# Two transformer blocks on one core: staged gated tiles, output products on other banks, four modulation chunks moved to the second feed-forward, and the opening in column halves

## The edit

- The gated tiles 0 to 3 are split early into a buffer of their own (`STAGE`, in space of `SEL`), ahead of the last tile, and the first output products of both feed-forwards read them there. The wait for the last gated tile moves to the third chunk of output weights. These products write banks 4 to 7 first and banks 0 to 3 second.
- The four modulation chunks of the mixer move to the second feed-forward, two at its first and two at its last pair.
- The opening computes scale and shift in halves of 512 columns (`vector(g)`, `ada_rows`, `ada_sums`). Four of the eight chunks are loaded ahead of the first feed-forward's first two chunks and four behind them. The first pair of the feed-forward is a function of its own (`first_pair`), in which products of the first four tiles stand between the rows of the second half. VectorE copies the transposed input out of PSUM in place of ScalarE.

```diff
+LATE_HERE = 2
...
+        STAGE = [SEL[:, h:h + 2].rearrange("p t d -> p (t d)").rearrange("p (k s) -> p k s", k=4) for h in (0, 2)]
...
+        def out_first(name):
+            return 4 if name in ("ffn0_out", "ffn1_out") else 0
+        def norm_sums(i):
+            return bank[0 if i == 2 else 4]
...
-            return first[f"ffn{i}"] + (2 * c if i else (0 if c == 0 else 5 + 4 * (c - 1)))
+            if i:
+                return first["ffn1"] + 2 * c + (LATE_HERE if c else 0)
+            return first["ffn0"] + (0 if c == 0 else 9 + 4 * (c - 1))
...
-        ada_first = tuple(range(ADA_FIRST))
+        ada_first = tuple(a if a < 4 else a + 2 for a in range(ADA_FIRST))
...
-                    stream_a.append((flat(A["w_ada"], 2 * (a % 4), 2, D * (1 - a // 4), D), 2, D, "ada_mm", a + 1))
+                    stream_a.append((flat(A["w_ada"], 4 * (a % 2), 4, D * (1 - a // 2 % 2) + 512 * (a // 4), 512), 4, 512,
+                                     "ada_mm", a + 1))
...
-        ada_chunks(ADA_FIRST)
+        ada_chunks(4)
+        def ada_at(c):
+            return ffn_at(0, c) + (2 if c else 6)
         def ffn_stream(i):
             first[f"ffn{i}"] = len(stream_a)
             w = A[f"w_ffn{i + 1}_in"]
@@ -410,19 +428,18 @@
                 stream_a.append((tall(w, 256 * c, 256), KT, 256, "ffn_a", FT * i + 2 * c + 2))
                 stream_a.append((tall(w, FF + 256 * c, 256), KT, 256, "ffn_b", FT * i + 2 * c + 2))
                 if i == 0:
-                    ada_chunks(3 if c in (0, 10) else 2)
+                    ada_chunks({0: 7, 10: 3}.get(c, 2))
+                elif c in (0, 10):
+                    ada_chunks(LATE_HERE)
...
-            if 2 <= c < 2 + ADA_ALL - ADA_FFN:
-                ada_mix[ADA_FFN + c - 2] = len(stream_a)
-                ada_chunks(1)
...
+            def first_high(i, part):
+                which, n = splits[i]
+                landed(act, which, n)
+                C = slice(CHUNK // 2 * part, CHUNK // 2 * part + CHUNK // 2)
+                made = A_(high(i)[0][:, C], ring[:, slots[which][n], C], ACT.Copy)
+                if part == 0:
+                    st.did(made)
+                else:
+                    made.then_inc(sem("w_high"), 1)
+            def first_norm():
+                act.wait_ge(sem("pool_step"), 4)
+                st.wait()
+                A_(small[:, 56:57], epsc[:, 0:1], ACT.Sqrt)
+                A_(small[:, 48:52], small[:, 60:64], ACT.Sqrt, scale=1.0 / D, bias=epsc[:, 0:1]).then_inc(sem("root"), 1)
+                def row(g):
+                    act.wait_ge(sem("ada_mm"), 2 * g + 2)
+                    if g >= 2:
+                        act.wait_ge(sem("ada_sum"), g - 1)
+                    evac(AROW[:, g % 2], bank[4 + g % 2][:], "ada_row")
+                def tile(k):
+                    act.wait_ge(sem("normed"), k + 1)
+                    A_(UP[0][:, k], U[:, k], ACT.Identity, bias=mod[:, k:k + 1]).then_inc(sem("t_high"), 1)
+                row(1)
+                first_high(0, 0)
+                act.wait_ge(sem("ada_mod"), 4)
+                tile(0)
+                tile(1)
+                first_high(1, 0)
+                tile(2)
+                tile(3)
+                first_high(0, 1)
+                first_high(1, 1)
+                row(2)
+                row(3)
+                act.wait_ge(sem("ada_mod"), ADA_FIRST)
+                for k in range(4, KT):
+                    tile(k)
...
-                for j in range(20, 22):
-                    tile(j, j)
+                tile(20, 20)
+                act.wait_ge(sem("t_low"), tiles_at[f"ffn{i}"] + KT)
+                for k in range(4):
+                    act.wait_ge(sem("ffn_g"), base + k + 1)
+                    tile_high(STAGE[0][:, k], G[:, k])
+                tile(21, 21)
                 def ready(k):
                     act.wait_ge(sem("ffn_g"), base + k + 1)
-                    if k == 0:
+                    if k == 4:
                         act.wait_ge(sem("ffn_b"), base + FT)
-                out_high(f"ffn{i}_out", FT, lambda k: G[:, k], UP, ready, 1 + 2 * i)
+                out_high(f"ffn{i}_out", FT, lambda k: G[:, k], UP, ready, 1 + 2 * i, True)
...
-                        ada(ffn_at(0, c) + 2 + m, now, a, 0 if it is None else it * 32)
+                        ada(ada_at(c) + m, now, a, 0 if it is None else it * 32)
+                def late_ada(c):
+                    for m in range(LATE_HERE):
+                        a = ADA_FFN + (LATE_HERE if c else 0) + m
+                        ada(ffn_at(1, c) + 2 + m, a, a)
...
+                        if c == 10 and s == 0:
+                            for k in range(4):
+                                tile_low(tiles_at[f"ffn{i}_out"] + k, STAGE, k, G[:, k])
+                            if i:
+                                late_ada(c)
+                        if c == 0 and s == 1 and i:
+                            late_ada(c)
...
-            nc.vector.tensor_copy(CZ[:, :, 0:1], csil[:].unsqueeze(2)).then_inc(sem("ada_cz"), 1)
-            def vector(v):
-                if v == 0:
-                    dve.wait_ge(sem("ada_mm"), 4)
-                    for h in range(2):
-                        nc.vector.tensor_copy(AROW[:, h], bank[4 + h][:]).then_inc(sem("ada_row"), 1)
-                dve.wait_ge(sem("ada_sum"), v + 1)
-                c = KT * (1 - v)
-                TTn(mod[:, c:c + KT], bank[7][:, 16 * v:16 * v + KT], par[:, PC["b_ada"] + c:PC["b_ada"] + c + KT], ALU.add)\
-                    .then_inc(sem("ada_mod"), 4)
-            dve.wait_ge(sem("keep"), 16)
-            roots(0)
-            vector(0)
-            dve.wait_ge(sem("ada_mod"), 4)
-            modulated_gains(0)
-            dve.wait_ge(sem("rstd"), 1)
-            st.wait()
-            for k in range(KT):
+            nc.vector.tensor_copy(CZ[:, :, 0:1], csil[:].unsqueeze(2)).then_inc(sem("opening"), 1)
+            def vector(g):
+                dve.wait_ge(sem("ada_sum"), g + 1)
+                c = KT * (1 - g % 2) + 4 * (g // 2)
+                TTn(mod[:, c:c + 4], bank[7][:, 4 * g:4 * g + 4], par[:, PC["b_ada"] + c:PC["b_ada"] + c + 4], ALU.add)\
+                    .then_inc(sem("ada_mod"), 2)
+                dve.wait_ge(sem("ada_mod"), 2 * g + 2)
+                if g % 2 == 0:
+                    C = slice(2 * g, 2 * g + 4)
+                    seq(STT(out=gains[:, C], in0=mod[:, c:c + 4], scalar=1.0, in1=par[:, PC["g_ffn1"] + 2 * g:PC["g_ffn1"] + 2 * g + 4],
+                            op0=ALU.add, op1=ALU.mult))
+            def first_low(i, part):
+                dve.wait_ge(*((sem("act_step"), TT + i + 1), (sem("w_high"), i + 1))[part])
+                n = slots["a"][splits[i][1]]
+                C = slice(CHUNK // 2 * part, CHUNK // 2 * part + CHUNK // 2)
+                TTn(ring_low[:, n, C], ring[:, n, C], high(i)[0][:, C].bitcast(F32), ALU.subtract)\
+                    .then_inc(sem(("opening", "w_low")[part]), 1)
+            def normed(k):
                 STT(out=U[:, k], in0=H[:, k], scalar=gains[:, k:k + 1], in1=bank[6][:],
                     op0=ALU.mult, op1=ALU.mult).then_inc(sem("normed"), 1)
-            vector(1)
-            weights_low(0)
-            dve.wait_ge(sem("ada_mod"), ADA_FIRST)
-            for k in range(KT):
+            def rest_of(k):
                 dve.wait_ge(sem("t_high"), tiles_at["ffn0"] + k + 1)
                 STT(out=UP[1][:, k], in0=U[:, k], scalar=mod[:, k:k + 1], in1=UP[0][:, k].bitcast(F32),
                     op0=ALU.add, op1=ALU.subtract).then_inc(sem("t_low"), 1)
-            weights_low(1)
+            dve.wait_ge(sem("ada_mm"), 2)
+            nc.vector.tensor_copy(AROW[:, 0], bank[4][:]).then_inc(sem("ada_row"), 1)
+            vector(0)
+            for k in range(KT):
+                dve.wait_ge(sem("x_tp"), k + 1)
+                nc.vector.tensor_copy(H[:, k], bank[k % 4][:]).then_inc(sem("x_h"), 1)
+                if k == 6:
+                    dve.wait_ge(sem("keep"), 16)
+                    roots(0)
+            dve.wait_ge(sem("x_h"), KT)
+            dve.wait_ge(sem("rstd"), 1)
+            normed(0)
+            vector(1)
+            first_low(0, 0)
+            rest_of(0)
+            normed(1)
+            rest_of(1)
+            normed(2)
+            first_low(1, 0)
+            rest_of(2)
+            normed(3)
+            rest_of(3)
+            first_low(0, 1)
+            first_low(1, 1)
+            vector(2)
+            for k in range(4, KT):
+                normed(k)
+            vector(3)
+            for k in range(4, KT):
+                rest_of(k)
...
-                if r % 2 == 0 and r // 2 < ADA_ALL - ADA_FFN:
-                    a = ADA_FFN + r // 2
-                    ada(ada_mix[a], a, a, buf=AC_MIX)
...
             def ada_rows(a):
                 landed(pe, "a", ada_first[a])
-                if a == 4:
-                    pe.wait_ge(sem("ada_row"), 2)
+                if a >= 4:
```

(127 more changed lines are left out.)

2 lines of the change are left out of this document (removed).

## The program it belongs to

```python
mod = cond @ w_ada[l] + b_ada[l]                     # 1024 x 9216 weights
sh1, sc1, gt1, sh2, sc2, gt2, sh3, sc3, gt3 = split(mod, 9)
u = modulate(rmsnorm(h, g_norm_ffn1[l]), sh1, sc1)   # x * (1 + scale) + shift
h = h + 0.5 * gt1 * swiglu(u, w_ffn1_in[l], w_ffn1_out[l])
u = modulate(rmsnorm(h, g_norm_mix[l]), sh2, sc2)
h = h + gt2 * token_mixing(u, ...)
u = modulate(rmsnorm(h, g_norm_ffn2[l]), sh3, sc3)
h = h + 0.5 * gt3 * swiglu(u, w_ffn2_in[l], w_ffn2_out[l])
def swiglu(u, w_in, w_out):
    a, b = split(u @ w_in, 2)                        # 1024 x 5632
    return (silu(a) * b) @ w_out                     # 2816 x 1024
```

## Baseline

| | |
|---|---|
| time, median of 3 runs | 2680.35 us (2680.21 to 2680.53) |
| profiled execution, span | 2683.6 us |
| PE busy | 2431.7 us (91%) |
| DVE busy | 1355.6 us (51%) |
| ACT busy | 860.8 us (32%) |
| DMA | 591.62 MB, mean 220 GB/s |

### Profiler output for the unedited kernel

The page is one execution under the profiler, slowest core; times in us unless marked ns, Lnnn a source line. Parts: engine busy times, 40 slices in busy tenths (PEclk is TensorE's granted clock), DMA queues, the critical chain, the costliest instruction groups (busy, mean ns, idle before and its releaser), DMA issues.

```text
span 2683.6 us, 38180 instructions
## 1 busy us (share of the span) xinstructions
PE 2431.7 (91%) x14539; PEld 1782.6 (66%) x14540; DVE 1355.6 (51%) x2767; ACT 860.8 (32%) x1484; POOL 214.5 (8%) x168
## 2 busy tenths in 40 slices
PE   6999999999999999999888888789989988888787
PEld 4888788777678888788755544447765765545454
DVE  5666645733442224543664344436965575344445
ACT  3222344656232224322321121114367331121122
POOL 0000002000000000000011111110036001111110
PEclk9999999999999999999989998899999999989899
DMA  8656432411232223223379999996220449999987
GB/s 280 213 192 198 150 102 73 141 47 64 100 105 94 94 101 101 97 79 113 154 306 422 422 422 422 422 412 230 66 108 9 150 183 419 422 422 422 422 335 307
DMA packets 201771, 591.62 MB, mean 220 GB/s; under 512 B 10512, under 2 KB 126432, under 8 KB 152784
## 3 DMA queue, kind: packets, MB, share of 16 engines
q1 hardware_dynamic: 198496, 575.47, 55.7%
q0 software_dynamic: 2896, 14.47, 1.7%
q10 hardware_dynamic: 288, 0.43, 0.1%
HBM read 588.17 MB, written 7.41 MB: 222 GB/s over the span
## 4 chain that ended last, share of the span: by engine, by line
PE 65%; DMA 22%; DVE 6%; ACT 3%; issue 3%; SPq 1%; POOL 1%; DVEq 0%; ACTq 0%; POOLq 0%
PE bank L2156 39%; DMA arena<-in_exp_w 19%; PE bank L2524 7%; PE bank L2248 4%; PE bank L2547 1%; DVE ring_low L1335 1%; SPq L598 1%; PE bank L2412 1%; PE bank L2335 1%; PE bank L2565 1%; PE bank L2759 1%; DMA ring<-in_exp_w 1%; PE bank L2728 1%; PE bank L2493 1%; PE bank L2494 1%
## 5 line engine op out<-in xcount | busy, mean ns | idle before, releaser
L2156 PE MATMUL bank<-parts 128*128 128x512 f32 x2624 | 816.7, 393 | 15.9 <-DVE parts L1341 6.5
L2156 PEld LDWEIGHTS bank<-parts 128*128 128x128 f32 x2624 | 495.0, 189 | 120.9 <-DVE arena L1402 7.3
L2156 PE MATMUL bank<-parts,ring_low 128*128 128x512 f32 x1312 | 513.5, 391 | 0.0
L2524 PE MATMUL bank<-ring,arena 128*32 128x256 f32 x2112 | 305.2, 449 | 83.4 <-DMA arena<-in_exp_w 83.4
L1335 DVE TENSOR_TENSOR ring_low<-ring,parts 128x2048 fp32r<-128x2048 f32 x109 | 245.3, 2253 | 192.3 <-ACT parts L827 183.3
L2524 PE MATMUL bank<-arena 128*32 128x256 f32 x2112 | 305.4, 449 | 31.9 <-issue 25.1
L2156 PEld LDWEIGHTS bank<-parts,ring_low 128*128 128x128 f32 x1312 | 248.2, 189 | 52.2
L827 ACT ACTIVATE parts<-ring 128x2048 fp32r<-128x2048 f32 x109 | 204.4, 1879 | 243.5 <-DMA ring<-in_w_ffn_in 112.7
L754 POOL COPY arena<-U 128x2048 f32<-128x2048 f32 x60 | 112.5, 1905 | 1769.1 <-PE bank L2524 1053.1
L2524 PEld LDWEIGHTS bank<-ring,arena 128*32 128x32 f32 x2112 | 142.2, 124 | 157.5 <-issue 134.1
L2524 PEld LDWEIGHTS bank<-arena 128*32 128x32 f32 x2112 | 145.6, 124 | 82.0 <-issue 49.2
(11 more groups left out here) (378 smaller groups left out, 3535.6 us busy)
## 6 DMA issues: line engine op xcount, KB each, us to landing
ring<-in_exp_w SPq DMA_DIRECT2D x188, 1024.0 KB, 18.8
arena<-in_exp_w SPq DMA_DIRECT2D x132, 1024.0 KB, 18.6
U<-in_exp_w SPq DMA_DIRECT2D x60, 1024.0 KB, 23.2
ring<-in_w_ffn_in SPq DMA_DIRECT2D x44, 1024.0 KB, 7.7
ring<-in_w_ada SPq DMA_DIRECT2D x36, 1024.0 KB, 5.5
ring<-in_w_ffn_out SPq DMA_DIRECT2D x20, 1024.0 KB, 5.1
ring<-in_w_in SPq DMA_DIRECT2D x18, 1024.0 KB, 5.1
ring<-in_conv_w_in SPq DMA_DIRECT2D x12, 1024.0 KB, 5.2
```

Of the source, the lines that this page charges most:

```text
L2156: i = mm(o, a[:, cols[0], cols[1]], b, start=first_ and n == 0, stop=last_ and n == 2)
L2524: x = mm(bank[p][lanes_at:lanes_at + LANES, 0:2 * P].rearrange("p (w n) -> p w n", w=2), XW[:, k, LANES * (2 * p + e):LANES * (2 * p + e) ...
```

## A guess before measuring

TensorE was taken to set the pace in both feed-forwards, so only its own waits count. From 2680.35 us, less 15 gained, plus 32 lost, the forecast was 2697 us, range 2686 to 2706, slower with 0.88.

## Timing with the edit

The edit cost 0.55% of the run time.

| | before | after |
|---|---|---|
| time, median | 2680.44 us (2680.21 to 2684.93, 4 runs) | 2696.64 us (2694.87 to 2698.30, 4 runs) |
| ratio, 95% interval | | 1.0055 [1.0041, 1.0069] |
| profiled execution, span | 2683.6 us | 2693.0 us |
| PE / DVE / ACT busy | 2431.7 / 1355.6 / 860.8 us | 2426.8 / 1358.7 / 857.4 us |
| DMA | 591.62 MB | 591.62 MB |

The change makes the kernel slower by 0.55%, about 15 us. The work is the same: the bytes are equal and TensorE is busy 5 us less. What grew is idle time. (Executions of one kernel differ by up to 4.7 us here, so the spans of two single executions are not subtracted; stages are compared by their starts.)

A forecast was written before the change was run, and what follows sets the result against it.

The forecast's parts named there:

- Nothing of the second pair is requested until the first has ended, and the chunk lands 19 us later: First feed-forward's opening: modulation chunks queue ahead of pair two's loads; its needed chunk comes fourth, about 19 us after pair one.
- The router's small loads share that time: After the first pair: the router's small loads start on the same semaphore as the four chunks; no separate size given.
- Rounding, rest and gate add 5 us: Second pair's first chunk, once landed: rounding, rest and the gate that waits for them add 5 us.
- Two modulation chunks on VectorE cost another 6 to 7 us of wait: Second pair's second chunk: VectorE first does two modulation chunks, 4.8 us each, costing another 6 to 7 us of wait.
- 2 us for the low clock: TensorE's products after the long pause run at low clock, adding 2 us.
- The first pair ends at 63 us: First feed-forward's opening: products start near 30 us, so the first pair ends at 63 us instead of 66.9 us.
- Three waits go, 11.2 us: TensorE's waits removed: two ahead of the feed-forwards' output products, 6.5 us together, and one in the mixer, 4.7 us.
- Later pairs can't give it back: Later pairs of the first feed-forward: bounded by TensorE, they can't recover the 32 us lost.
- 15 us of gain: Whole kernel: the three removed waits and the earlier end of the first pair together gain 15 us.
- 32 of loss: Around the second pair: late chunk, its preparation, VectorE's modulation chunks and the low clock together lose 32 us.
- The rival: Second pair's loads: the queue stall is absent or hidden and gains stand alone at 2665 us; faster was given 0.07.

## Afterwards

### Why the prediction was right, and where two of its terms were off

The main cause of the slowdown is the order of loads behind the new opening. The first pair's two weight chunks now sit in ring slots whose next users are modulation chunks, and SyncE, which issues in order, waits there for the first pair to end, while the second pair's chunks, whose slots are free from 39 and 44 us on, stand behind. TensorE then idles for 24.5 us where it went on without a pause before. With the old opening put back, and all else as changed, the kernel took 2669.4 us, 0.47% less than before; with the new opening it takes 0.55% more. With only the second pair's two loads issued ahead of the three that block them, it took 2687.0 us (ratio to before 1.0018); with VectorE also making the second pair's rests ahead of its modulation chunks, 2674.9 us (0.9971).

Point by point:

- *Nothing of the second pair is requested until the first has ended, and the chunk lands 19 us later.* Right: 19.5 us from that end to the start of its rounding. With only these two loads issued ahead, the wait fell from 24.5 to 12.2 us. The 19 us were no direct reading: in the kernel before, four chunks took 21.9 us (61.46 to 83.34), the first of them alone, since its load waited only for `ffn_a`, which then came at 61.46 us, 5.4 us ahead of the pair's end, and the other three from 66.90 us on. By the Trainium skill, page "DMA: Bandwidth & Descriptors", section "Anatomy of one DMA — SWDGE (gpsimd) path", a semaphore wait happens on the issuing sequencer, before the transfer is dispatched, and not in the DMA engines. The trace agrees, on SyncE's queue: from 18.3 to 63.8 us it holds seven modulation chunks, and no chunk of the second pair leaves before 63.85 us.
- *The router's small loads share that time.* Right, and now sized: started 109 us later, they left the fourth chunk there after 13.3 us instead of 19.5. By the Trainium skill, page "DMA: Bandwidth & Descriptors", section "Queues, rings and completion order", each DMA engine takes turns between the queue rows it has work for. The 6.2 us fit this, as GpSimd's loads and SyncE's are in different queues of the profile; how the DMA engines shared their time no run here shows.
- *Rounding, rest and gate add 5 us.* Right: 81.66 to 86.64 us.
- *Two modulation chunks on VectorE cost another 6 to 7 us of wait.* The mechanism was right: with VectorE's order changed as well as the loads', both waits were gone and one of 8.7 us came a pair later. The wait was 4.3 us, because the product that ran meanwhile was slow itself, 7.54 instead of 5.45 us; at full clock it would have been 6.4.
- *2 us for the low clock.* Too small: this is one term that was mis-sized. The shift at the second pair's end is +29.1 us; the first pair's earlier end gives -4.8 and the waits +28.9, so 5.0 us are products below full clock, 2.1 in the first 24 and 2.9 behind. The 2.1 us only took the place of waiting for VectorE; what the low clock added to the time is 2.9 us. The clock granted was 0.79 and 0.84 over the 29 us after the pause, against 1.00 before. The Trainium skill, page "TensorE: Matmul & The Clock Gate", section "What's actually happening", has the clock at 1.2 GHz when TensorE has been idle and at 2.4 GHz when busy; the rows agree, two products that overlap taking 1.22 us behind the pause and 0.62 at full clock.
- *The first pair ends at 63 us.* 62.1, a gain of 4.8 us instead of 4.
- *Three waits go, 11.2 us.* They went, but this term was mis-sized too: the prediction left out the slow products behind two of them. The mixer gave 6.8 us for its 4.7. The first output products gave 6.4 us for their 4.9; before, the 96 products behind that wait took 23.40 us against 21.8 at full clock. The second feed-forward's 1.6 us gave 1.1 (the shift is +14.4 us at its start and +13.3 in its output products), and the norm behind it took them back.
- *Later pairs can't give it back.* Right but for 1.5 us: the shift is +29.1 us at the second pair's end and +27.6 at the third's, since the kernel before had a wait of 1.2 us of its own there. Through the pairs behind it stays at +27.6.

Forecast were 15 us of gain and 32 of loss. By the shifts it is 18 of gain (4.8, 6.4 and 6.8) and 32 of loss (29.1 + 4.8, less 1.5 at the third pair). The net was forecast at 17 and is 14 to 16. The gain is 3 us larger because the slower products behind two of the waits went too (some 3.6 us) and the opening gave 0.8 us more, while the second feed-forward's 1.6 us are missing. The loss came out as forecast partly by luck: about 1 us more for the clock stands against the 1.5 us of the third pair, of which the prediction knew nothing.

The rival, that the stall is hidden and the gains stand alone at 2665 us, is refuted by the wait of 24.5 us. The kernel with the old opening, which has neither the stall nor the opening's 4.8 us, took 2669.4 us; less the 4.8 us that is 2664.6, an estimate that agrees with the 2665 for a hidden stall. The half-column opening has not been shown to be worth its place in any form: with both repairs it took 2674.9 us (ratio 0.9971), and without it 2669.4 (0.9953). Its 4.8 us are less than the 8.7 us wait that VectorE's three displaced modulation chunks, and the load whose slot one of them held, then cost. A form in which these chunks are loaded before the first pair ends was not tried.

### What to carry to other kernels

When loads move in an in-order queue over a ring, follow for each slot who frees it, and look for the first load that waits for work still to come: everything behind it waits too, even for free slots. Then ask the same of the engine that shares its time between urgent and patient work, since repairing only one of the two here left 16 or 29 us of wait and repairing both left 9. A pause of TensorE of nearly 5 us cost a third to a half more in slow products behind it (4.9 us cost 1.6 more, 4.7 us cost 2.5), and taking it away gave that back too.

### What the runs showed of the hardware

- Behind a pause of 24.5 us, and one of 4.3 us soon after it, TensorE's next 96 products took 5.0 us more than at full clock, of which 2.9 were added to the time. A pause of 4.9 us was followed by 1.6 us of it (96 products in 23.40 us, against 21.8), one of 4.7 us in the mixer by about 2.5 (25.09 against 22.58 us for the same 96), and one of 1.6 us by 0.2 (96 in 22.02 us).
- Small loads weigh far more than their bytes. The router's weights and biases and three norm vectors, under 1 MB and mostly in rows of 32 to 256 bytes, delayed four 1 MB chunks by 6.2 us. Over the stretch of the wait 281 GB/s were moved with them (62.1 to 81.6 us) and 330 without (61.5 to 81.0 us), at a DMA share of 1.05 and 1.04: the DMA engines were as busy either way.
